# Query latent weights loaded and scaled later, squares issued one block sooner, in a three-branch decoder layer on eight cores

## The chip, the cores and the metric

The kernel runs on all 8 cores of one Trainium2 chip, two dies of four cores. No core sends anything to another. The metric is the device time of the slowest core in microseconds. In the text PE is TensorE, DVE is VectorE, ACT is ScalarE, POOL is GpSimd (which here only issues transfers) and SP the engine that issues the rest of the transfers.

## What is computed

One decoder layer on x of 8192 tokens by 2048 features, cut to what matters here:

```python
h = rmsnorm(x, g_pre)
u, v, z_a, c_q, c_kv, k_rope, z_b, q_m, z_m = split(h @ w_in)
y_a = chunked_spatial_gating(u, v, ...) * silu(z_a)
y_b = latent_attention(c_q, c_kv, k_rope, ...) * silu(z_b)   # q from rmsnorm(c_q), k and v from rmsnorm(c_kv)
y_m = memory_attention(q_m, mem, ...) * silu(z_m)
merged = sum_n sigmoid(h @ w_gate_n + b_n) * (y_n @ w_branch_n)
out = x + rmsnorm(merged @ w_out, g_post)
```

## The kernel before

Each core owns 1024 tokens (eight blocks of 128) and computes all branches for them. The latent keys of all 8192 tokens it computes itself, so that no core needs another's.

The first 390 us are that latent phase: 16 tiles of 512 tokens, `for u in range(16)` with `tile_main(u)`. The list ORDER says which 512 tokens a tile holds; where that number n is even the tile also has a block of own tokens (`own`), for which the query latent c_q is needed too. A tile's x comes as 16 feature chunks by 512 tokens in bf16, 2 MB, into one of two buffers (`xa`, u % 2); the load for tile u+2 is issued by POOL after tile u and waits for the buffer. For each block b of 128 tokens PE multiplies the x of that block with `wca` (512 columns of c_kv at L517 and 64 of k_rope at L518, 16 chunks each, in four quarters q). For an own block it multiplies with `wcq` (512 columns of c_q, L515, 16 chunks); the slot for this stands after block 3 in tile u=2 and after block 0 in the others. Both weights are first scaled by g_pre, feature by feature, by DVE (`scale_w`, L424); `wcq` is loaded by one transfer of 2 MB, named wcQ. `lat_out` copies a block's product out of its PSUM bank (DVE, L524) and squares it with a running sum (ACT, L525); the banks rotate over four.

The norm of x needs the squares of x. ACT makes them in four quarters of four chunks, `sq`: quarter 0 at L504, quarters 1 to 3 at L542 (in the first two tiles all at L504). At the end of the tile PE sums over the features with matmuls against ones: L558 for own tiles (128 columns, 16 matmuls) and L566 (one column, 64 matmuls). Both read all four quarters. DVE and ACT then make the reciprocals (L569 to L576), scale the blocks (L578) and turn k_rope (L585 to L590). `tile_tail(u - 1)` transposes the previous tile's latents (PE at L606, L613 and L631); ACT at L617 and L622 and DVE at L619 and L635 copy them out. It stands after block 1 of the tile. Between the tiles DVE also makes the sine and cosine tables for the own tokens in five portions (`qops`, L438 to L479), the last of which ends on ACT (L449, L452).

Every engine runs its instructions in the order of the program. `Sched` finds the waits from the names that an instruction reads and writes: one name is one thing, and a reader waits for its last writer. All sixteen instructions of `scale_w` on `wcq` write the one name "wcQ".

Behind the latent phase come the attention of 16 heads and the other branches.

Of the kernel before, what the change touches and what calls it, by code (L numbers as in the profile page):

```python
# [5 lines left out]
F32 = mybir.dt.float32  # L6
BF16 = mybir.dt.bfloat16
I32 = mybir.dt.int32
AF = mybir.ActivationFunctionType
# [248 lines left out]
def build():  # L258
# [8 lines left out]
    wcQ_d = dt("wcQ", [P, 16, 512], F32, kind="ExternalInput").ap()  # L267
# [28 lines left out]
    def v3(kb, a, b, dtype=BF16):  # L296
        return v2(kb, a * b, dtype).rearrange("p (a b) -> p a b", a=a)

    def place(name, kb, nkb):
        sc.place(name, (int(kb * 1024), int(nkb * 1024)))  # L300
# [4 lines left out]
    def pregs(b, n=2):  # L305
        return tuple("ps%d" % (b + i) for i in range(n))
# [47 lines left out]
    def rot(name, n):  # L354
        v = cnt_[name] % n
        cnt_[name] += 1
        return v
# [59 lines left out]
        sc.dma("pool", ldx, "xa0_%d" % q, 1, writes=(("xa", 0, q),))  # L417
    sc.dma("pool", lambda h, sem: h.dma_start(out=ident[:], in_=ident_d[:, :]).then_inc(sem, 16), "ident", 1, writes=("ident",))
    load_xa(1, 4)
    sc.dma("pool", lambda h, sem: h.dma_start(out=wcq[:, :, :], in_=wcQ_d[:, :, :]).then_inc(sem, 16), "wcQ", 1, writes=("wcQ",))  # L420

    def scale_w(ks, w_, reg):
        for k in ks:
            sc.add("dve", lambda h, k=k: h.tensor_scalar(out=w_[:, k, :], in0=w_[:, k, :], scalar1=small[:, SM_GPRE + k:SM_GPRE + k + 1],  # L424
                                                       scalar2=None, op0=ALU.mult), reads=(reg, "small"), writes=(reg,))
# [67 lines left out]
    def tile_main(u):  # L493
# [34 lines left out]
        if u < NQ:  # L528
            banks = [rot("mb", 4) for _ in range(4)]
            for q in range(4):  # L530
                for b in range(4):
                    lat(b, banks[b], q, 0)
                if u == 1 and q == 2:
                    tile_tail(0)
            for b in range(4):
                lat_out(b, banks[b])
            for op in tops[-2:] if u == 0 else ():
                op()
        else:
            for b in range(4):  # L540
                if b > 0:
                    sc.add("act", lambda h, b=b: h.activation(out=sq[:, 4 * b:4 * b + 4, :], in_=xt[:, 4 * b:4 * b + 4, :], func=AF.Square),  # L542
                           reads=(("xa", xb_, b),), writes=(("sq", b),))
                accs = [(b, 0)] + ([(4, 1)] if own and b == (3 if u == NQ_ else 0) else [])
                for slot, is_q in accs:
                    bank = rot("mb", 4)
                    for q in range(4):
                        lat(0 if is_q else b, bank, q, is_q)
                    lat_out(slot, bank)
                if b == 1:  # L550
                    tile_tail(u - 1)
# [105 lines left out]
        place(("pT", i), 153 + 2 * i, 2)  # L657
    rt1 = v2(143, 512, F32)
    place("rt1", 143, 2)
    maskb = v3(161, 8, 128)  # L660
    place("maskb", 161, 2)
    on = [v3(163 + i, 3, 128) for i in range(2)]
# [195 lines left out]
    for u in range(16):  # L858
        if u == 0:
            tile_main(0)  # L860
            sc.dma("pool", lambda h, sem: h.dma_start(out=tri[:], in_=tri_d[:, :]).then_inc(sem, 16), "tri", 1, writes=("tri",))
        else:
            tile_main(u)
        if u + 2 < 16:
            load_xa(u + 2, 1)
        if u == 1:
            scale_w(range(16), wcq, "wcQ")
        if u == 2:
            wsh.prefetch()
        if 1 <= u < 6:  # L870
            for op in qops[3 * (u - 1):3 * u]:
                op()
# [40 lines left out]
    def scale_stg(k):  # L913
        i = 8 + k % 2 if k < 8 else k - 8
        sc.add("dve", lambda h: h.scalar_tensor_tensor(out=hT(k), in0=stg[i], scalar=small[:, SM_GPRE + k:SM_GPRE + k + 1],
                                                     in1=rstd_o, op0=ALU.mult, op1=ALU.mult), reads=(("stg", i), "rstd_o", "small"), writes=(("hT", k),))

    MSC = float(512.0 ** -0.5)
    pl_z = []
    for c in range(16):  # L920
# [31 lines left out]
    for k in range(16):  # L952
        place(("ym", k), 32 + 2 * k, 2)

    def mixed(hd, wh, wr):
        a = q_units(hd, wh, wr)
        out = []
        for t in range(6):
            out += a[2 * t:2 * t + 2] + tile_units(t, wh, wr)
        return out  # L960
# [5 lines left out]
    for g, s in enumerate(all_steps):  # L966
        i, hd = s["i"], s["hd"]
        if i == n_ab and hd + 1 < NHEAD:
            whn, wrn = head_weights()
            fill = mixed(hd + 1, whn, wrn)  # L970
            done, span_, base = 0, n_c, n_ab
        elif i == 0:
            if hd > 0:
                fill = []
                for t in range(6, 16):
                    fill += tile_units(t, whn, wrn)
            done, span_, base = 0, n_ab - 1, 0
        if hd == NHEAD - 1:
            if i == 0:
                wsz.prefetch(2)  # L980
            if i == n_ab:
                for k in range(8, 16):
                    load_stg(k)
                wsz.prefetch(6)
                sc.dma("pool", lambda h, sem: h.dma_start(out=v2(189, 4096), in_=memT[:, :]).then_inc(sem, 16), "memn", 1, writes=("memn",))
            if i >= n_ab + 5 and i - n_ab - 5 < 8:
                scale_stg(8 + i - n_ab - 5)
        if hd == 0 and i >= 4 and i < 12:
            sl = slice((i - 4) * 128, (i - 3) * 128)
            sc.add("dve", lambda h, sl=sl: h.reciprocal(out=rstd_o[:, sl], in_=rstd_o[:, sl]), reads=("rstd_o",), writes=("rstd_o",))  # L990
        if 1 <= hd < 9:
            if i == 0:
                load_stg(hd - 1)
            if i == n_ab:
                scale_stg(hd - 1)
        if g + 1 < len(all_steps):
            emit_qk(all_steps[g + 1])
            emit_exp(all_steps[g + 1])
        emit_min(s)
        goal = min(len(fill), -(-len(fill) * (i - base + 1) // span_))  # L1000
        while done < goal:
            fill[done]()
            done += 1
        if i == per_head - 1:
            fill, done = [], 0
        if g in pend:
            pend.pop(g)()
        for s in ([all_steps[g - 1]] if g else []) + ([s] if g + 1 == len(all_steps) else []):
            ob = emit_pv(s)
            if s["last"]:  # L1010
                pend[g + 2] = emit_final(s, ob)
    for g in sorted(pend):
        pend[g]()


    def next_pair():
        return 2 * rot("pp", 3)

    def single():
        return 6 + rot("sg", 2)  # L1020

    def proj(ws, act3, act_regs, parts=(range(16),)):
        w, wr = ws.next()
        w3 = w.rearrange("p (k c) -> p k c", k=16)
        b = next_pair()
        for ks in parts:
            sc.add("pe", lambda h, ks=ks: mm32(b, w3, act3, h, ks), reads=(wr,) + tuple(act_regs[ks.start:ks.stop]), writes=pregs(b))
        return b

    def mem_k(c):  # L1030
        w, wr = wsz.next()
# [439 lines left out]
```

## Time and profile before

| | |
|---|---|
| median of 3 runs | 3503.81 us |
| lowest and highest | 3240.55 and 3646.15 us |
| the profiled execution | 3240.4 us |
| its span (core 4, the slowest) | 3238.5 us |
| PE busy | 3136.9 us, 97% of the span |
| DVE, ACT, POOL busy | 1181.8, 1020.9, 154.0 us |
| chain that ended last | PE 91%, DVE 3%, DMA 3%, issue 1%, ACT 1% |
| mean granted clock of PE | 0.988 of full |

The page cuts the span in 40 slices of 81 us; a digit is the busy share in tenths. These are the slices of PE and of the DMA engines:

```profile
PE   5999999999999999999999998999999999999998
DMA  9555300000000000000047785245443444444485
```

The first slice is the one in which PE is half busy and the DMA engines are full.

### The profile page before, as it was taken

The numbers are of one execution on the slowest core, as the hardware profiler recorded it, in microseconds if no ns is written. First come the engines' busy times: TensorE is split into PE (matmuls) and PEld (weight loads), VectorE is DVE, ScalarE is ACT, GpSimd is POOL, SyncE is SP. The second block draws the span as 40 slices with busy tenths as digits, with TensorE's granted clock in tenths as the row PEclk, the third lists the DMA queues.
The fourth block names the chain that finished last, engine by engine and source line by source line (L and its number), as shares of the span: only waits on it lengthen the run. The fifth ranks groups of instructions, "written<-read, shape, count | busy, mean of one in ns | idle before, by whom it ended". The sixth has DMA issues, their size and how long they took to land.

```text
span 3238.5 us, 61861 instructions; the slowest of 8 cores (3231.2 to 3238.5 us)
## 1 busy us (share of the span) xinstructions
PE 3136.9 (97%) x25408; PEld 1926.5 (59%) x25408; DVE 1181.8 (36%) x2246; ACT 1020.9 (32%) x1211; POOL 154.0 (5%) x292
## 2 busy tenths in 40 slices
PE   5999999999999999999999998999999999999998
PEld 3555577777777777777775444444444444444443
DVE  5444454444444444444451004326143111111115
ACT  3565444444444444444442111111110000000012
POOL 1000000000000000000001110000000000000010
PEclk8999999999999999999999999999999999999999
DMA  9555300000000000000047785245443444444485
GB/s 164 97 99 89 66 8 15 15 15 15 15 15 8 8 8 8 8 8 8 16 102 119 130 135 87 46 85 98 74 81 67 76 75 78 78 75 76 78 169 156
DMA packets 49811, 208.08 MB, mean 64 GB/s; under 512 B 5888, under 2 KB 6016, under 8 KB 46336
## 3 DMA queue, kind: packets, MB, share of 16 engines
q0 software_dynamic: 41472, 174.15, 32.0%
q1 hardware_dynamic: 8064, 29.99, 3.3%
q8 instruction: 207, 3.39, 0.4%
q14 instruction: 68, 0.56, 0.1%
HBM read 369.85 MB, written 8.39 MB: 117 GB/s over the span
## 4 chain that ended last, share of the span: by engine, by line
PE 91%; DVE 3%; DMA 3%; issue 1%; ACT 1%; POOL 0%; DVEq 0%; SPq 0%; ACTq 0%; POOLq 0%
PE ps L312 24%; PE ps L1355 10%; PE ps L828 8%; PE ps L786 8%; PE ps L792 8%; PE ps L762 7%; PE ps L742 7%; PE ps L517 4%; PE ps L1407 3%; PE ps L1232 3%; DMA AR<-xaT 2%; PE ps L1141 2%; PE ps L713 1%; PE ps L1087 1%; PE ps L1038 1%
## 5 line engine op out<-in xcount | busy, mean ns | idle before, releaser
L804 ACT ACTIVATE AR<-ps 128x768 bf16<-128x768 f32 (+1 forms) x656 | 603.6, 920 | 668.7 <-PE ps L792 595.8
L312 PE MATMUL ps<-AR 128*128 128x512 bf16 x3584 | 788.3, 380 | 1.8 <-DVE AR L1179 1.8
L312 PEld LDWEIGHTS ps<-AR 128*128 128x128 bf16 x3584 | 350.2, 98 | 421.7 <-issue 5.0
L828 PE MATMUL ps<-AR 128*128 128x129 bf16 x4608 | 373.2, 221 | 8.2 <-DVE AR L767 5.2
L786 PE MATMUL ps<-AR 128*128 128x256 bf16 (+2 forms) x2176 | 358.6, 279 | 1.8 <-DVE AR L728 0.9
L792 PE MATMUL ps<-AR 128*128 128x256 bf16 (+2 forms) x2176 | 358.4, 279 | 0.0
L828 PEld LDWEIGHTS ps<-AR 128*128 128x128 bf16 x4608 | 303.5, 98 | 73.7 <-issue 10.5
L1355 PE MATMUL ps<-AR 128*128 128x512 bf16 x1536 | 340.9, 380 | 0.0
L517 PE MATMUL ps<-AR 128*128 128x512 bf16 x1024 | 268.1, 391 | 35.1 <-DMA AR<-xaT 35.1
L762 PE MATMUL ps<-AR 128*128 128x128 bf16 x4096 | 289.8, 220 | 4.6 <-DVE AR L585 3.7
L762 PEld LDWEIGHTS ps<-AR 128*128 128x128 bf16 x4096 | 259.9, 98 | 56.9 <-issue 6.9
L742 PE MATMUL ps<-AR 128*128 128x512 bf16 x1024 | 284.0, 380 | 1.9 <-DVE AR L746 1.9
L746 DVE CAST AR<-ps 128x512 bf16<-128x512 f32 x256 | 176.7, 690 | 254.0 <-PE ps L742 254.0
L1355 PEld LDWEIGHTS ps<-AR 128*128 128x128 bf16 x1536 | 150.8, 98 | 181.8 <-issue 2.1
L323 POOL DMA_DIRECT2D AR<-wts x256 | 135.7, 532 | 2567.9 <-PE ps L828 1266.9
L767 DVE CAST AR<-ps 128x512 bf16<-128x512 f32 x256 | 177.5, 693 | 219.2 <-PE ps L762 213.2
L1336 ACT ACTIVATE AR<-ps,smallc 128x1024 f32<-128x1024 f32 x48 | 53.5, 1114 | 604.4 <-PE ps L312 604.4
L792 PEld LDWEIGHTS ps<-AR 128*128 128x128 bf16 x2176 | 198.8, 98 | 54.6
L518 PE MATMUL ps<-AR 128*128 128x64 bf16 x1024 | 200.6, 196 | 0.0
L517 PEld LDWEIGHTS ps<-AR 128*128 128x128 bf16 x1024 | 102.7, 100 | 161.3 <-issue 49.9
L786 PEld LDWEIGHTS ps<-AR 128*128 128x128 bf16 x2176 | 173.5, 98 | 9.4 <-issue 2.7
L1361 DVE TENSOR_TENSOR AR<-ps,AR 128x1024 f32<-128x1024 f32 x32 | 39.2, 1225 | 375.3 <-PE ps L1355 375.3
(158 smaller groups left out, 2317.6 us busy)
## 6 DMA issues: line engine op xcount, KB each, us to landing
AR<-wts POOLq DMA_DIRECT2D x256, 512.0 KB, 5.1
AR<-xaT POOLq DMA_DIRECT2D x14, 2048.0 KB, 15.5
AR<-xoT SPq DMA_DIRECT2D x16, 512.0 KB, 4.8
AR<-xo SPq DMA_DIRECT2D x8, 1024.0 KB, 10.7
y<-AR SPq DMA_DIRECT2D x16, 512.0 KB, 6.7
AR<-xaT POOLq DMA_DIRECT2D x8, 512.0 KB, 29.8
AR<-rows SPq DMA_DIRECT2D x12, 256.0 KB, 5.7
AR<-wcA POOLq DMA_DIRECT2D x4, 576.0 KB, 16.9
```

Source lines behind the costliest of these rows:

```text
L312: ins = h.matmul(ps[:, out_pair_b + half, :], w3[:, k, :], act3(k)[:, half * 512:(half + 1) * 512], start=(k == 0), stop=(k == 15))
L517: h.matmul(ps[:, bank, :], xs, wca[:, k, 0:512], start=(k == 0), stop=(k == 15))
L518: ins = h.matmul(ps[:, kr, b * 64:(b + 1) * 64], xs, wca[:, k, 512:576], start=(k == 0 and (u >= NQ or b == 0)), stop=(k == 15), skip_grou ...
L742: ins = h.matmul(ps[:, b, :], wh[:, k, 256:384], ckvn[:, k, t * 512:(t + 1) * 512], start=(k == 0), stop=(k == 3))
L746: sc.add("dve", lambda h: h.tensor_copy(out=kT[:, t * 512:(t + 1) * 512], in_=ps[:, b, :]), reads=pregs(b, 1), writes=(("kT", t),))
L762: ins = h.matmul(ps[:, b, bi * 128:(bi + 1) * 128], ckvn[:, k, blk * 128:(blk + 1) * 128], wh[:, k, 384:512], start=(k == 0), stop=(k == 3))
L767: sc.add("dve", lambda h: h.tensor_copy(out=vaug[:, t * 4:(t + 1) * 4, 0:128], in_=ps[:, b, :].rearrange("p (a b) -> p a b", a=4)), reads= ...
L786: h.matmul(ps[:, sb + r, i * n:(i + 1) * n], kT[:, kb * 128:(kb + 1) * 128], q_[:, c0:c1], start=(i == 0), stop=False, skip_group_check=True)
L792: ins = h.matmul(ps[:, sb + r, i * n:(i + 1) * n], kpe2[:, kb * 128:(kb + 1) * 128], r_[:, c0:c1], start=False, stop=True, skip_group_chec ...
L804: sc.add("act", lambda h: h.activation(out=pT[pt][:, :, 0:w], in_=ps[:, sb:sb + 2, 0:w], func=AF.Exp), reads=pregs(sb), writes=(("pT", pt),))
L828: ins = h.matmul(ps[:, ob, o:o + 129], pT[pt][:, r, i * n + (j - s["jl"]) * 128:i * n + (j - s["jl"] + 1) * 128], vaug[:, kb, :], start=(k ...
L1355: ins = h.matmul(ps[:, b2 + half, :], w3[:, k, :], yfn(k)[:, half * 512:(half + 1) * 512], start=(k == 0), stop=(k == 15))
```

## The change

Three things in the diff act, and a few don't. The load of wcQ leaves the head of the program and is issued after the load for u=2. The sixteen scaling instructions leave the place after tile 1 and stand inside tile 2, right ahead of the query product. In the tiles from u=2 on the squares of quarters 1, 2 and 3 are issued in blocks 0, 1 and 2 and no longer in blocks 1, 2 and 3. The rest (a constant NEARLY of 8 in the place of the number 8, two helpers moved up in the text, arguments of `proj` that no call uses, a name rt0 that no instruction uses) leaves every engine's order as it was.

```diff
     load_xa(1, 4)
-    sc.dma("pool", lambda h, sem: h.dma_start(out=wcq[:, :, :], in_=wcQ_d[:, :, :]).then_inc(sem, 16), "wcQ", 1, writes=("wcQ",))
...
             for b in range(4):
-                if b > 0:
-                    sc.add("act", lambda h, b=b: h.activation(out=sq[:, 4 * b:4 * b + 4, :], in_=xt[:, 4 * b:4 * b + 4, :], func=AF.Square),
-                           reads=(("xa", xb_, b),), writes=(("sq", b),))
+                for q in ((1,), (2,), (3,), ())[b]:
+                    sc.add("act", lambda h, q=q: h.activation(out=sq[:, 4 * q:4 * q + 4, :], in_=xt[:, 4 * q:4 * q + 4, :], func=AF.Square),
+                           reads=(("xa", xb_, q),), writes=(("sq", q),))
                 accs = [(b, 0)] + ([(4, 1)] if own and b == (3 if u == NQ_ else 0) else [])
                 for slot, is_q in accs:
+                    if is_q and u == NQ_:
+                        scale_w(range(16), wcq, "wcQ")
                     bank = rot("mb", 4)
...
         if u + 2 < 16:
             load_xa(u + 2, 1)
-        if u == 1:
-            scale_w(range(16), wcq, "wcQ")
+        if u == 0:
+            sc.dma("pool", lambda h, sem: h.dma_start(out=wcq[:, :, :], in_=wcQ_d[:, :, :]).then_inc(sem, 16), "wcQ", 1, writes=("wcQ",))
```

On POOL, from the four quarters of x for u=1 on to the loads of weights, stood before:

```order
L406 DMA AR<-xaT 128x2048 x4
L420 DMA AR<-wcQ 128x8192
L861 DMA trib<-tri 128x128
L406 DMA AR<-xaT 128x8192 x3
L323 DMA AR<-wts 128x2048 x2
```

and now:

```order
L406 DMA AR<-xaT 128x2048 x4
L864 DMA trib<-tri 128x128
L406 DMA AR<-xaT 128x8192
L870 DMA AR<-wcQ 128x8192
L406 DMA AR<-xaT 128x8192 x2
L323 DMA AR<-wts 128x2048 x2
```

The whole loads (128x8192) are those of u=2, 3 and 4; wcQ moved behind the first of them.

On DVE, from the end of tile 1 to the statistics of tile 2, stood before (the scaling is L424 x16, a block's copy L524, the copies of the previous tile's transposes L619):

```order
L590 TENSOR_TENSOR AR<-AR 128x8x32 x2
L424 TENSOR_SCALAR AR<-AR,smallc 128x512 x16
L479 TENSOR_SCALAR AR<-AR,smallc 128x1024
L438 TENSOR_SCALAR AR<-AR 128x1024
L524 COPY AR<-ps 128x512 x2
L619 TENSOR_SCALAR AR<-ps,smallc 128x512 x2
L524 COPY AR<-ps 128x512 x3
L569 TENSOR_SCALAR stat<-ps 128x4
```

and now (the lines are one lower or higher, since the text moved):

```order
L591 TENSOR_TENSOR AR<-AR 128x8x32 x2
L478 TENSOR_SCALAR AR<-AR,smallc 128x1024
L437 TENSOR_SCALAR AR<-AR 128x1024
L523 COPY AR<-ps 128x512 x2
L620 TENSOR_SCALAR AR<-ps,smallc 128x512 x2
L523 COPY AR<-ps 128x512 x2
L423 TENSOR_SCALAR AR<-AR,smallc 128x512 x16
L523 COPY AR<-ps 128x512
L570 TENSOR_SCALAR stat<-ps 128x4
```

The sixteen moved behind the copies of four blocks, ahead of the copy of the query product.

On ACT, tile 3 (an own tile, so that two L525 stand in block 0) was before:

```order
L504 ACTIVATE AR<-AR 128x2048
L525 ACTIVATE AR,stat<-AR 128x512 x2
L542 ACTIVATE AR<-AR 128x2048
L525 ACTIVATE AR,stat<-AR 128x512
L617 ACTIVATE AR<-ps,smallc 128x512 x2
L622 ACTIVATE AR<-ps 128x512
L542 ACTIVATE AR<-AR 128x2048
L525 ACTIVATE AR,stat<-AR 128x512
L542 ACTIVATE AR<-AR 128x2048
L525 ACTIVATE AR,stat<-AR 128x512
```

and is now:

```order
L503 ACTIVATE AR<-AR 128x2048
L541 ACTIVATE AR<-AR 128x2048
L524 ACTIVATE AR,stat<-AR 128x512 x2
L541 ACTIVATE AR<-AR 128x2048
L524 ACTIVATE AR,stat<-AR 128x512
L618 ACTIVATE AR<-ps,smallc 128x512 x2
L623 ACTIVATE AR<-ps 128x512
L541 ACTIVATE AR<-AR 128x2048
L524 ACTIVATE AR,stat<-AR 128x512 x2
```

Each square (128x2048) moved ahead of the L525 that it stood behind, and three of them now stand ahead of the tail of the previous tile (L618, L623), where two stood.

## Rows read from the trace of the kernel before

**Rows 1.** The page's head: span, and the range of the cores.

```profile
span 3238.5 us, 61861 instructions; the slowest of 8 cores (3231.2 to 3238.5 us)
```

**Rows 2.** The chain that ended last, its start: start us, us, what.

```profile
5.35 28.75 DMA AR<-xaT
...
39.15 35.06 DMA AR<-xaT
```

**Rows 3.** Timeline of POOL: start us, us, instruction, [idle before <-releaser].

```profile
9.33 0.60 POOL L420 DMA_DIRECT2D AR<-wcQ  x1
...
57.55 0.53 POOL L406 DMA_DIRECT2D AR<-xaT  x1 [17.87 <-PE ps L518]
```

**Rows 4.** Issues up to 70 us (median landing us); a stretch's busy us, clock, DMA share.

```profile
AR<-xaT POOLq DMA_DIRECT2D x2, 2048.0 KB, 31.6
...
AR<-wcQ POOLq DMA_DIRECT2D x1, 2048.0 KB, 51.0
...
60.40:74.30 13.90, 0.00 (x0) 0.00 (x0) 10.78 (x31) 0.48 (x3) 0.00 (x0) 0.52 1.02 168
```

**Rows 5.** Timeline of PE: a start after idling, starts of u=2 and u=3.

```profile
27.28 0.58 PE L517 MATMUL ps<-AR 128*128 128x512 bf16 x1 [2.68 <-DMA AR<-xaT]
...
74.57 0.58 PE L517 MATMUL ps<-AR 128*128 128x512 bf16 x1 [16.16 <-DMA AR<-xaT]
...
98.99 0.38 PE L517 MATMUL ps<-AR 128*128 128x512 bf16 x1
```

**Rows 6.** Waits of PE, 75 to 410 us (total, times, longest); two in the timeline.

```profile
PE ps L566 <- ACT AR L542: 7.5, 6, 3.2
...
PE ps L558 <- ACT AR L542: 2.5, 2, 1.5
...
144.02 1.85 PE L566 MATMUL ps<-ones,AR 128*128 128x1 bf16 x64 [3.23 <-ACT AR L542]
...
276.62 1.74 PE L566 MATMUL ps<-ones,AR 128*128 128x1 bf16 x64 [0.50 <-ACT AR L542]
```

**Rows 7.** Timeline of PE: first matmuls of u=5 and u=11, four of u=15.

```profile
145.73 0.59 PE L517 MATMUL ps<-AR 128*128 128x512 bf16 x1
...
279.46 0.61 PE L517 MATMUL ps<-AR 128*128 128x512 bf16 x1
...
365.25 0.61 PE L517 MATMUL ps<-AR 128*128 128x512 bf16 x1
...
365.74 0.61 PE L517 MATMUL ps<-AR 128*128 128x512 bf16 x1
...
368.88 0.38 PE L517 MATMUL ps<-AR 128*128 128x512 bf16 x1
...
369.13 0.38 PE L517 MATMUL ps<-AR 128*128 128x512 bf16 x1
```

**Rows 8.** Timeline of DVE: the scaling of wcq, the copy of block 3 of u=2.

```profile
66.05 7.25 DVE L424 TENSOR_SCALAR AR<-AR,smallc 128x512 bf16<-128x512 bf16 x16
...
93.31 0.69 DVE L524 COPY AR<-ps 128x512 f32<-128x512 f32 x1 [3.23 <-PE ps L518]
```

**Rows 9.** Timeline of ACT in u=4, and the first L525 of u=5.

```profile
133.58 0.63 ACT L525 ACTIVATE AR<-AR 128x512 bf16<-128x512 f32 x1 [6.53 <-DVE AR L524]
...
139.03 1.91 ACT L542 ACTIVATE AR<-AR 128x2048 bf16<-128x2048 bf16 x1
...
141.98 1.89 ACT L542 ACTIVATE AR<-AR 128x2048 bf16<-128x2048 bf16 x1
...
158.10 0.61 ACT L525 ACTIVATE AR<-AR 128x512 bf16<-128x512 f32 x1
```

**Rows 10.** The end of u=5 on PE: core 4 (first row), core 5 (the rest).

```profile
169.09 1.05 PE L558 MATMUL ps<-AR,ones 128*128 128x128 bf16 x16 [1.01 <-ACT AR L542]
...
170.29 1.05 PE L558 MATMUL ps<-AR,ones 128*128 128x128 bf16 x16 [2.95 <-ACT AR L542]
...
172.81 0.59 PE L517 MATMUL ps<-AR 128*128 128x512 bf16 x1
```

More of the change, by code:

```diff
@@ L659, in build @@
     place("rt1", 143, 2)
+    rt0 = v2(179, 512, F32)
+    place("rt0", 179, 2)
     maskb = v3(161, 8, 128)
@@ L916, in scale_stg @@
                                                      in1=rstd_o, op0=ALU.mult, op1=ALU.mult), reads=(("stg", i), "rstd_o", "small"), writes=(("hT", k),))
+    NEARLY = 8
     MSC = float(512.0 ** -0.5)
@@ L953, in build, with next_pair, single, proj @@
         place(("ym", k), 32 + 2 * k, 2)
+    def next_pair():
+        return 2 * rot("pp", 3)
+    def single():
+        return 6 + rot("sg", 2)
+    def proj(ws, act3, act_regs, parts=(range(16),), b=None, later=None):
+        w, wr = ws.next(0 if later is None else 3)
+        w3 = w.rearrange("p (k c) -> p k c", k=16)
+        b = next_pair() if b is None else b
+        for ks in parts:
+            if later is not None and ks.start > 0:
+                later.append(lambda ks=ks: sc.add("pe", lambda h: mm32(b, w3, act3, h, ks), reads=(wr,) + tuple(act_regs[ks.start:ks.stop]), writes=pregs(b)))
+                continue
+            sc.add("pe", lambda h, ks=ks: mm32(b, w3, act3, h, ks), reads=(wr,) + tuple(act_regs[ks.start:ks.stop]), writes=pregs(b))
+        return b
     def mixed(hd, wh, wr):
@@ L981, in build @@
             if i == n_ab:
-                for k in range(8, 16):
+                for k in range(NEARLY, 16):
                     load_stg(k)
-                wsz.prefetch(6)
+                wsz.prefetch(NEARLY - 2)
                 sc.dma("pool", lambda h, sem: h.dma_start(out=v2(189, 4096), in_=memT[:, :]).then_inc(sem, 16), "memn", 1, writes=("memn",))
-            if i >= n_ab + 5 and i - n_ab - 5 < 8:
-                scale_stg(8 + i - n_ab - 5)
+            if i >= n_ab + 5 and i - n_ab - 5 < 16 - NEARLY:
+                scale_stg(NEARLY + i - n_ab - 5)
         if hd == 0 and i >= 4 and i < 12:
@@ L990, in build @@
             sc.add("dve", lambda h, sl=sl: h.reciprocal(out=rstd_o[:, sl], in_=rstd_o[:, sl]), reads=("rstd_o",), writes=("rstd_o",))
-        if 1 <= hd < 9:
+        if 1 <= hd < 1 + NEARLY:
             if i == 0:
@@ L1013, in build @@
         pend[g]()
[L1016 to L1028, printed above, removed]
     def mem_k(c):
```

## The prediction, made before the changed kernel was timed

> **What bounds the kernel now.** I read the page's head first: the eight cores end within 7.3 us of each other, so what holds on the slowest, core 4, holds for all [rows 1]. PE is busy for 97% of the span and is 91% of the chain that ended last, so a change is worth what it takes out of PE's idle time or adds to it. The chain of waits shows the first idle stretch: two transfers of x, of 28.75 us and 35.06 us [rows 2]. The second, issued at 39.15, is the x of the third tile (u=2). POOL issues wcQ, the query latent weights, at 9.33 [rows 3]. wcQ lands 51.0 us later, at 60.3; this x lands at 74.2. The DMA engines are full from 60.4 to 74.3 [rows 4]. So the x of u=2 is not slow, it stands behind wcQ in one queue: its 2 MB take 74.2 - 60.3 = 13.9 us. PE has nothing from 58.4 on and starts u=2 at 74.57, after 16.16 us of idling [rows 5].
>
> The second kind of idle time is the end of a tile. The matmuls at L558 and L566 read all four square quarters, and from u=3 to the last tile PE waits eight times for a square made at L542, 7.5 + 2.5 = 10.0 us [rows 6]. Behind some of these waits a tile's first 128x512 matmuls start 0.48 us apart, where they start 0.24 us apart otherwise [rows 7]. That is the lower of PE's two clock levels (1.2 and 2.4 GHz). 7 to 8 matmuls at 0.24 us too much are 1.7 us each time. Core 4 has four such stretches after u=2; rows 7 show starts of three, at 145.73, at 279.46 and around 365.
>
> **The change, part by part.** *wcQ behind x.* POOL now waits for the first x buffer (39.15), issues x of u=2, then wcQ. The queue is full either way, so x moves up by wcQ's time. That is 13.9 us by the x behind it. The other bound: from the end of the first x, 5.35 + 28.75 = 34.1, to 60.3 two loads of 2 MB pass (x of u=1 in four parts, and wcQ), 13.1 us each [rows 2, 4]. I take 13.3, near the one that has wcQ in it: PE starts u=2 at 61.3 instead of 74.57. wcQ lands near 74.3, where x landed before. The x of u=3 is issued at 57.55 as before [rows 3] and stands behind both, in a queue with the same bytes. Two 2 MB loads have a median of 31.6 us and the first took 35.06, so it landed 28.1 us after its issue, at 85.7 [rows 2, 4]: ten us ahead of its use. What POOL issues later waits for buffers, not for this.
>
> *The scaling.* Its 16 instructions took DVE 7.25 us from 66.05 on [rows 8], inside PE's 16.16 us, and cost nothing. Now they stand in u=2 between the copy of block 3 and the copy of the query product. The query product (L515, 16 matmuls) reads wcQ, and all 16 instructions write one name, so it waits for the last. The copy they stand behind needs PE's block 3: it starts at 93.31, 0.1 us after PE's last matmul of that block. So nothing hides them. PE idles 0.1 + 0.6 (copy) + 7.25 + 0.15 (hand over, an estimate from the 0.1 above) = 8.1 us. Queued behind the query product are L558, L566 and all of u=3, so the whole stream moves. The squares are done by then, and wcQ has landed (74.3) before block 3 ends (93.2 - 13.3 = 79.9), so the load adds nothing. After 2.68 us of idling PE was at the low level at 27.28 [rows 5], so it will be after 8.1 us: another 1.7 us. Sum: -13.3 + 8.1 + 1.7 = -3.5 us.
>
> The Trainium skill's "VectorE: DVE Perf Modes" (section on the TRN2 errata) prices a VectorE instruction from SBUF to SBUF at 58 cycles plus the elements over the mode's factor at 0.96 GHz: for 512 elements in the fourfold mode 0.19 us, for sixteen 3.1 us, an estimate by which this part would come to -7.6. The trace has 7.25 us for these very instructions (0.45 each, each waiting for the one before), and I go by the trace.
>
> *Squares one block sooner.* Squares 1, 2 and 3 of a tile move one block up. ACT has room for the first: ahead of the first L525 of u=4 it is idle for 6.53 us, waiting for DVE's copy [rows 9]. The last square then starts where the third started: in u=4 at 139.03 instead of 141.98. It ends near 140.9, PE is ready at 144.02 - 3.23 = 140.8, and 0.3 us of 3.23 stay [rows 6, 9]. The step back is 2.9 us in the other tiles too (a square, an L525 and its readout), more than any other wait of core 4 (2.5 us over two at L558, 7.5 - 3.2 = 4.3 over five at L566). u=5 is the exception. There ACT comes late from a sine table, and L525 follows at 158.10 with no idle time. One more square ahead pushes L525, the tail of u=4 (L617, L622) and all behind it back by 1.9 us, and the last square ends only some 0.5 us sooner. Its wait is 1.01 us on core 4, where u=5 began at the low clock level, but 2.95 on core 5, where it didn't [rows 10]. If core 4's stretch at 145.73 goes, u=5 waits like core 5's, 2.95 - 0.5 = 2.4. So 0.3 + 2.4 of 10.0 stay: -7.2 us.
>
> *The clock.* Every low stretch follows a wait, of 3.23 us at 144.02 and of 0.50 at 276.62 [rows 6]. No tile end without a wait has one: u=3 begins at 98.99 at the full level [rows 5]. All four should go, and one come behind u=5, as on core 5 at 172.81: 3 x 1.7 = 5.1 us. The two ends are 0 (all stay, the one-column matmuls of L566 being the cause and not the wait) and -6.8 (none comes). I take -5.1, since the starts without a wait are clean. The sum is -3.5 - 7.2 - 5.1 = -15.8. Behind the tiles no engine's order changes, and PE is 9 tenths busy there, so the gain is carried to the end. 3240.4 us of the profiled execution less 15.8 is 3224.6. That execution is at the lowest of the runs shown; their median, 3503.8, is 8% above it. The forecast is for an execution like the profiled one.
>
> **Rivals.**
> *A, the low stretches stay.* A wait of 0.50 us is enough for the one at 279.46, so the wait itself may not be what decides, and L566 stands in every tile. Then -3.5 - 7.2 = -10.7: 3229.7. For it speaks how short that wait is, against it every clean start.
> The Trainium skill's "TensorE: Matmul & The Clock Gate" (HAM oscillation) has idle waits between bursts of matmuls throttle PE again, each time anew; by it the new 8.1 us wait costs its stretch. The starts at 27.28 and 74.57 agree.
> *B, x doesn't come sooner.* If outstanding transfers shared the engines and did not follow each other, x and wcQ would both land near 74.2. The stall stays: 8.1 + 1.7 - 7.2 - 5.1 = -2.5: 3237.9. Against it: both were outstanding from 39.15, and x took 13.9 us behind wcQ.
> *C, slower: the early square delays ACT's tail in every tile.* That needs less than 1.9 us of idle time ahead of the first L525. L617 and with it DVE's copies come 1.9 us later, and PE, which needs the banks, waits for them in 13 tiles instead of for squares: 24.7 - 3.5 = +21.2: 3261.6. u=5 has no idle time, which speaks for it; u=4 has 6.53 us, and a bank is wanted again only four products on. It decides from 3.5 / 13 = 0.3 us a tile.
> *D, the stall isn't there* (PE starts the query product before the last scaling, or DVE scales before the copy). The order and the one name forbid it. -13.3 - 7.2 - 5.1 = -25.6: 3214.8.
>
> **From this to the numbers.** Forecast 0.60, A 0.22, B 0.07, C 0.06, D 0.05. The likeliest alone: 3219 to 3229 (u=5's wait between 0.5 and 2.4 us, x by 13.1 or 13.9, one clock stretch more or less, and 2 us either way for cores that differ). Towards B above and D below the range is 3214 to 3238. A measurement of this kernel tells about 2%, 65 us, from no change, and no case comes near it: faster 0.01, same 0.97, slower 0.02 (C with a second delay).
>
> **What would show it.** PE's idle time ahead of u=2 near 3 us and its start at 61.3: the load. A new wait of 8 us for the scaling ahead of the query product, with slow matmuls behind it: the stall. u=3 beginning at 95.5: their sum. Of the waits for squares only u=5's left, with at most 0.3 us in u=4: the squares. Full level at the starts of all tiles from u=3 but u=6: the clock. I am wrong if x lands near 74, if ACT's tail comes later in tiles other than u=5, or if low stretches stand behind tile ends without a wait.

## The result, and the profile after

The changed kernel takes 3225.6 us in the median of nine runs; set against the kernel before in turns on one chip, the ratio is 0.9952, with an interval of 0.9938 to 0.9966. That is 15.6 us less than 3241, and lies within the 2% called no change. Some executions of either kernel take longer, most of them by 1% to 18% at a lower granted clock on one die or both, and the ratios, as well as the times given for the runs below, leave them out. The forecast was 3224.6 us, with a gain of 15.8. A second series of the changed kernel gave 0.9950.

The head of the page after:

```profile
span 3222.8 us, 61858 instructions; the slowest of 8 cores (3213.5 to 3222.8 us)
```

The slowest core is now core 3, 15.7 us below the slowest of before [rows 1]. But the cores lie further apart: the eight spans have a mean of 3217.5 us, where those of before have 3236.2, so the mean fell by 18.7. What this difference means is said further below.

POOL's timeline and the issues up to 70 us (median landing in us) answer to [rows 3, 4]:

```profile
40.08 0.53 POOL L406 DMA_DIRECT2D AR<-xaT  x1 [30.20 <-ACT AR L524]
40.60 0.54 POOL L870 DMA_DIRECT2D AR<-wcQ  x1
58.48 0.53 POOL L406 DMA_DIRECT2D AR<-xaT  x1 [17.34 <-PE ps L517]
...
AR<-xaT POOLq DMA_DIRECT2D x2, 2048.0 KB, 23.2
...
AR<-wcQ POOLq DMA_DIRECT2D x1, 2048.0 KB, 31.9
```

In the chain that ended last the x of u=2 now takes 20.68 us instead of 35.06 [rows 2]:

```profile
40.08 20.68 DMA AR<-xaT
```

So the x of u=2 lands at 60.8, wcQ at 40.60 + 31.9 = 72.5, and the x of u=3, whose landing time is 2 x 23.2 - 20.7 = 25.7 us, at 84.2.

PE's timeline at the places that the prediction speaks of (core 3; start us, us, instruction, idle before and releaser):

```profile
61.11 0.59 PE L516 MATMUL ps<-AR 128*128 128x512 bf16 x1 [1.78 <-DMA AR<-xaT]
...
88.86 6.11 PE L514 MATMUL ps<-AR 128*128 128x512 bf16 x16 [8.10 <-DVE AR L423]
...
97.30 0.38 PE L516 MATMUL ps<-AR 128*128 128x512 bf16 x1
...
137.74 1.74 PE L567 MATMUL ps<-ones,AR 128*128 128x1 bf16 x64 [0.29 <-ACT AR L541]
...
161.81 1.54 PE L559 MATMUL ps<-AR,ones 128*128 128x128 bf16 x16 [2.06 <-ACT AR L541]
...
164.90 0.59 PE L516 MATMUL ps<-AR 128*128 128x512 bf16 x1
```

The 16.16 us ahead of u=2 [rows 5] have become 1.78; a new wait of 8.10 stands ahead of the query product (L514); u=4's wait is 0.29 instead of 3.23 [rows 6]; u=5's is 2.06. The cause of the new wait is in DVE's timeline: the sixteen scaling instructions take 7.25 us as in [rows 8], but start when the copy of block 3 is done:

```profile
80.86 0.69 DVE L523 COPY AR<-ps 128x512 f32<-128x512 f32 x1 [3.23 <-PE ps L517]
81.47 7.25 DVE L423 TENSOR_SCALAR AR<-AR,smallc 128x512 bf16<-128x512 bf16 x16
```

The waits of PE from 75 to 400 us (total us, times, longest) show what is left:

```profile
PE ps L514 <- DVE AR L423: 8.1, 1, 8.1
PE ps L765 <- DVE AR L586: 3.7, 1, 3.7
PE ps L559 <- ACT AR L541: 2.1, 1, 2.1
...
PE ps L567 <- ACT AR L541: 0.3, 1, 0.3
```

Eight waits for a square, 10.0 us [rows 6], have become two, 2.4 us. L765 belongs to what follows the sixteen tiles, and so do the two rows left out.

### The profile page after: what moved, and what is told of

It reads as the page before. It is cut to its first block, busy times and chain, and to the rows that moved or that the text cites. A ratio compares the mean times of both kernels' runs of the same rounds, so it can differ in the third digit from the quotient of the medians.

```text
span 3222.8 us, 61858 instructions; the slowest of 8 cores (3213.5 to 3222.8 us)
## 1 busy us (share of the span) xinstructions
PE 3135.9 (97%) x25408; PEld 1926.4 (60%) x25408; DVE 1180.4 (37%) x2246; ACT 1021.2 (32%) x1211; POOL 153.3 (5%) x292
## 4 chain that ended last, share of the span: by engine, by line
PE 94%; DVE 2%; DMA 2%; issue 1%; ACT 1%; POOL 0%; DVEq 0%; SPq 0%; ACTq 0%; POOLq 0%
PE ps L312 24%; PE ps L1362 10%; PE ps L831 8%; PE ps L789 8%; PE ps L795 8%; PE ps L765 7%; PE ps L745 7%; PE ps L516 6%; PE ps L1414 3%; PE ps L1239 3%; PE ps L1148 2%; DMA AR<-xaT 2%; PE ps L716 1%; PE ps L514 1%; PE ps L1094 1%
## 5 line engine op out<-in xcount | busy, mean ns | idle before, releaser
L765 PE MATMUL ps<-AR 128*128 128x128 bf16 x4096 | 289.8, 220 | 4.6 <-DVE AR L586 3.7
L765 PEld LDWEIGHTS ps<-AR 128*128 128x128 bf16 x4096 | 259.8, 98 | 56.9 <-issue 6.9
## 6 DMA issues: line engine op xcount, KB each, us to landing
AR<-xaT POOLq DMA_DIRECT2D x14, 2048.0 KB, 15.7
```

The source lines that it names most:

```text
L765: ins = h.matmul(ps[:, b, bi * 128:(bi + 1) * 128], ckvn[:, k, blk * 128:(blk + 1) * 128], wh[:, k, 384:512], start=(k == 0), stop=(k == 3))
```

## A finer measure than the time: where the tiles end

One or two us of a part are hard to see in times of 3225 us, all the more as the time is that of the slowest of eight cores. The traces have a better mark: after the last tile every core waits once, 3.7 us, for DVE's L586 (L585 before). The matmul behind this wait was read on all eight cores of each kernel. On core 3, after:

```profile
378.48 1.86 PE L765 MATMUL ps<-AR 128*128 128x128 bf16 x16 [3.73 <-DVE AR L586]
```

The mean of the eight starts is called the tiles' end below, each from one profiled execution (differences are taken before rounding):

| kernel | tiles' end, mean (lowest to highest), us | against before | time, ratio to before | interval |
|---|---|---|---|---|
| before | 393.8 (391.2 to 397.3) | | 1 | |
| changed | 375.8 (373.1 to 378.5) | -18.0 | 0.9952 | 0.9938 to 0.9966 |
| changed, second series | 377.2 (373.9 to 379.3) | -16.6 | 0.9950 | 0.9932 to 0.9967 |
| e1 load part alone | 390.5 (386.8 to 392.9) | -3.3 | 0.9994 | 0.9983 to 1.0005 |
| e2 squares part alone | 378.0 (374.5 to 381.1) | -15.8 | 0.9958 | 0.9943 to 0.9973 |
| e3 no scaling | 367.6 (365.5 to 369.3) | -26.2 | 0.9917 | 0.9898 to 0.9937 |
| e4 load late, scaling early | 374.2 (370.4 to 376.8) | -19.5 | 0.9945 | 0.9925 to 0.9964 |
| e5 another tile third | 373.8 (372.0 to 376.3) | -20.0 | 0.9943 | 0.9923 to 0.9962 |
| e6 sine later | 373.6 (370.7 to 376.0) | -20.2 | 0.9938 | 0.9918 to 0.9957 |
| e7 four names | 371.7 (370.3 to 374.0) | -22.1 | 0.9935 | 0.9912 to 0.9957 |
| e8 e5 and e6 | 370.0 (368.9 to 371.2) | -23.7 | 0.9928 | 0.9909 to 0.9948 |
| e9 four names, spread, sine later | 364.7 (363.4 to 366.1) | -29.0 | 0.9912 | 0.9895 to 0.9929 |

Two executions of the changed kernel differ by 1.4 us in this mean, which is its uncertainty as far as the runs show it.

## The experiments

The diffs are against the changed kernel. First the same kernel once more, as a yardstick (no edit):

> The changed kernel once more, on the same chip as the run beside it: 3224 to 3226, and 15 us under the kernel before.

It gave 0.9950, 0.0002 from the first series, with a median of 3224.3 us. The slowest core of the profiled execution is core 2, where it was core 3.

**e1, the load part alone.** The squares go back to their old places.

```diff
-                for q in ((1,), (2,), (3,), ())[b]:
+                for q in ((), (1,), (2,), (3,))[b]:
```

> The changed kernel with its squares put back in their old blocks: only the load of wcQ behind x and the scaling inside tile 2 are left of the change. Theory of the record: -13.3 (x comes sooner) + 8.1 (PE waits for the sixteen scalings) + 1.7 (low clock level behind it) = -3.5 us against the kernel before, about 3237. PE starts u=2 at 61.3, waits 8.1 us ahead of its query product, and the eight waits for squares (10 us together) and the low stretches behind them are there as before. Rival: the parts are not additive, the squares wait less here because the stream stands differently, and more than 3.5 us are gained.

The time cannot be told from before (0.9994, interval up to 1.0005), the tiles' end is 3.3 us earlier, against 3.5 forecast. The waits for squares are back, 7.1 to 10.2 us by core (waits of PE, 75 to 400 us, core 5, the core with the least):

```profile
PE ps L514 <- DVE AR L423: 8.1, 1, 8.1
PE ps L559 <- ACT AR L541: 4.4, 2, 2.9
...
PE ps L567 <- ACT AR L541: 2.7, 5, 0.8
```

and with them the low level. The start of a tile on core 0, whose L567 had waited 0.50 us:

```profile
277.49 0.52 PE L516 MATMUL ps<-AR 128*128 128x512 bf16 x1
...
278.35 0.61 PE L516 MATMUL ps<-AR 128*128 128x512 bf16 x1
```

So the load part neither gives nor takes more than a few us, and the low stretches belong to the squares.

**e2, the squares part alone.** wcQ is issued and scaled where it was before the change.

```diff
     load_xa(1, 4)
+    sc.dma("pool", lambda h, sem: h.dma_start(out=wcq[:, :, :], in_=wcQ_d[:, :, :]).then_inc(sem, 16), "wcQ", 1, writes=("wcQ",))
...
-                    if is_q and u == NQ_:
-                        scale_w(range(16), wcq, "wcQ")
...
-        if u == 0:
-            sc.dma("pool", lambda h, sem: h.dma_start(out=wcq[:, :, :], in_=wcQ_d[:, :, :]).then_inc(sem, 16), "wcQ", 1, writes=("wcQ",))
+        if u == 1:
+            scale_w(range(16), wcq, "wcQ")
```

> The kernel before with only the squares issued one block sooner. Theory: of 10 us of waits for squares 2.4 to 2.7 stay, and three low clock stretches go: -7.2 - 5.1 = -12.3 us against the kernel before, about 3228. PE starts u=2 at 74.5 after 16 us of idling as before. Rival A of the record (the low stretches come from the one-column matmuls and not from the waits): -7.2 only, about 3233, and low stretches at the starts of u=9, 11 and 15.

Nearly the whole gain: 0.9958, 13.6 us of 3241, and 15.8 us at the tiles' end, against 12.3 forecast. By the times the two parts add up: 1.9 + 13.6 = 15.5, of 15.6 for both. By the tiles' end 3.3 + 15.8 = 19.1, where both together gave 18.0 and 16.6; the rest is of the size of the two executions' difference. Its waits (core 2) show the old stall for x, and the squares' waits at the numbers of the changed kernel (2.1 us at L558, and 0.3 at L566):

```profile
PE ps L517 <- DVE AR L424: 15.0, 1, 15.0
...
PE ps L558 <- ACT AR L542: 2.1, 1, 2.1
```

The name L424 as releaser of the 15.0 us is inferred; the x of u=2 ends this wait, as in [rows 5].

**e3, the price of the scaling alone.** `scale_w` of wcq is left out, so the query latents are computed with unscaled weights; all else stays.

```diff
                 for slot, is_q in accs:
-                    if is_q and u == NQ_:
-                        scale_w(range(16), wcq, "wcQ")
                     bank = rot("mb", 4)
```

> The changed kernel without the sixteen scaling instructions on wcq (the query latent weights stay unscaled, a part of the computation is left out). It takes away what PE waits for in u=2. Theory: the wait of 8.1 us and its low stretch of 1.7 us go and nothing takes their place, about 9.8 us under the changed kernel, 3214. Rival: wcQ or the x of u=3 (landing near 86) is what would be waited for next, and only part of the 9.8 us comes back.

0.9917 against 0.9952: 11 us, where the interval of the one ratio is some 6 us to either side and that of the other 4.5; by the tiles' end 367.6 against 376.5 (the mean of the two executions of the changed kernel), 8.9 us. The forecast for stall and its low stretch was 9.8. There is no wait ahead of the query product. So the whole of the new wait is the sixteen instructions in front of it, and neither wcQ's landing nor anything else holds the product. The rival named before this run is seen too, in small: with the stall gone, PE waits 1.7, 1.1 and 1.7 us for the x of u=3 on cores 1, 2 and 4, and comes to u=3 behind its x on the other five.

**e4, the load late but the scaling early.** DVE scales behind tile 1, as before, while wcQ comes behind the x of u=2.

```diff
                 for slot, is_q in accs:
-                    if is_q and u == NQ_:
-                        scale_w(range(16), wcq, "wcQ")
...
         if u == 0:
             sc.dma("pool", lambda h, sem: h.dma_start(out=wcq[:, :, :], in_=wcQ_d[:, :, :]).then_inc(sem, 16), "wcQ", 1, writes=("wcQ",))
+        if u == 1:
+            scale_w(range(16), wcq, "wcQ")
```

> The changed kernel with the scaling put back behind tile 1, so that only its place in DVE's order differs. DVE then waits for wcQ (74.3) from 66 on and scales until 81.5, with the copies of the first four token blocks of u=2 behind it. Theory: PE does its four blocks in four banks, waits about 2.3 us for the first bank, then about 5 us at the tile's end for the last square, since ACT stands behind DVE's copies: against the changed kernel's 8.1 + 1.7 us about 2 to 3 us less, 3221 to 3222. Rival: PE hides most of it and the gain against the changed kernel is 7 us or more, or the tail of tile 1 holds PE at block 1 and it is slower than the changed kernel.

Some 2 us better than the changed kernel, by the ratio as at the tiles' end (374.2 against 376.5), as expected, though two executions of one kernel differ by 1.4 us; the time is 3222.3 us. DVE (core 4) now waits for wcQ, and everything of u=2 queues behind the scaling:

```profile
73.19 7.26 DVE L423 TENSOR_SCALAR AR<-AR,smallc 128x512 bf16<-128x512 bf16 x16 [6.73 <-DMA AR<-wcQ]
...
81.82 1.28 DVE L523 COPY AR<-ps 128x512 f32<-128x512 f32 x2
```

The copies of the first blocks, which free the banks, come at 81.82, and PE waits for them and, at the tile's end, for a square that ACT makes late. Waits of PE, 75 to 400 us, core 4:

```profile
PE ps L557 <- ACT AR L541: 4.2, 2, 2.2
PE ps L514 <- DVE AR L523: 3.8, 1, 3.8
```

3.8 and 2.1 take the place of the 8.1 (the other 2.1 at L557 is u=5's, as ever). The row also shows wcQ's landing, 73.19, next to the forecast's 74.3. Part of the stall is thus owed to where the sixteen instructions stand, but not most of it: as long as wcQ lands at 73 and its scaling is one piece of 7.3 us, DVE can't serve the banks beside it.

**e5, another tile third.** The third tile is not an own one, so that the query product comes a tile later, and the scaling is split in two, 8 behind the copy of block 2 and 8 behind that of block 3.

```diff
-    ORDER = [1, 3, 0, 2, 5, 4, 7, 6, 9, 8, 11, 10, 13, 12, 15, 14]
+    ORDER = [1, 3, 5, 0, 2, 4, 7, 6, 9, 8, 11, 10, 13, 12, 15, 14]
...
-                    if is_q and u == NQ_:
-                        scale_w(range(16), wcq, "wcQ")
...
+                if b >= 2 and u == NQ_:
+                    scale_w(range(8 * b - 16, 8 * b - 8), wcq, "wcQ")
```

> The changed kernel with tiles in the order 1, 3, 5, 0, 2, 4, ... so that u=2 has no own block, and with the sixteen scalings in two groups behind the copies of blocks 2 and 3 of u=2. The query product that needs them comes in u=3 behind its first block, about 3.9 us after that tile's start (77 + 8). Theory: the scaling ends near 84 and PE wants it near 85, so the 8.1 us wait and its low stretch go without a successor: about 9.8 us under the changed kernel, 3215. DVE's statistics of u=2 come about 3 us later, which may leave PE a wait of 1 to 2 us for a square at the end of u=3. Rival: the load of wcQ (74) plus DVE's lateness is what PE waits for in u=3, and half of the gain or more is lost.

This missed: 3221.5 us, not 3215. The stall for the scaling is gone, but u=2 without the query product is some 5 us shorter, and PE comes to u=3 before its x. On core 3:

```profile
84.83 0.58 PE L516 MATMUL ps<-AR 128*128 128x512 bf16 x1 [2.86 <-DMA AR<-xaT]
```

All eight cores have this wait, up to 7.1 us on core 6, and behind it the low level on each: a granted clock of 0.73 on core 3 from 84.8 to 94.8. The prediction had the x of u=3 land at 85.7, ten us ahead of its use. Here it lands between 84.6 and 88.6; the ten us were there only because the stall filled them. **A second bound lay hidden under the stall**: without the stall and with a shorter tile, the load queue holds PE until u=3 can start at 84.8 to 89.3 us.

**e6, the sine later.** What remains of the squares' waits is u=5's, for which the prediction blamed the sine's place ahead of u=5 in ACT's queue. The two last operations of the query's preparation go behind block 3 of u=5.

```diff
                 if b == 1:
                     tile_tail(u - 1)
+                if b == 3 and u == 5:
+                    for op in qops[-2:]:
+                        op()
...
         if 1 <= u < 6:
-            for op in qops[3 * (u - 1):3 * u]:
+            for op in qops[:-2][3 * (u - 1):3 * u]:
                 op()
```

> The changed kernel with the two sine table activations for the own tokens (ACT) taken from behind tiles 4 and 5 and put behind block 3 of tile 5. It tests why u=5 keeps its wait. Theory: ACT comes late in u=5 from these and their table load; without them it has idle time ahead of its first L524, the square moved ahead of it costs nothing, and the wait of 2.06 us at the end of u=5 goes, with the low clock stretch behind it that four of eight cores show: 2.1 to 3.8 us under the changed kernel, 3221 to 3222.5, and no core has a low stretch between u=3 and the last tile. Rival: the low stretch stays, since L567 alone makes it, or the waits move to u=6, whose statistics now stand behind the activations.

3220.1 us and 373.6 at the tiles' end, 2.9 us before the changed kernel's. In the changed kernel ACT (core 3) has this ahead of u=5's squares:

```profile
147.56 1.28 ACT L448 ACT_TABLE_LOAD   x1 [6.90 <-DVE AR L445]
148.86 1.15 ACT L448 ACTIVATE AR<-AR,stat 64x1024 f32<-64x1024 f32 x1
...
153.51 0.61 ACT L524 ACTIVATE AR<-AR 128x512 bf16<-128x512 f32 x1
```

The 6.90 us of waiting for DVE's L445 are what makes ACT late, and the table and the sine's 2.4 us come on top; two squares of 1.9 us each follow, then L524 without a gap. With the sine moved, PE has no wait at L562 (L559 of the changed kernel) on any core. What is new is a small wait, on core 6:

```profile
PE ps L617 <- DVE AR L594: 0.8, 1, 0.8
```

And no low stretch stands between u=3 and the last tile on any of the eight cores, although L570, the one-column matmuls, still stands at every tile's end:

```profile
161.15 1.74 PE L570 MATMUL ps<-ones,AR 128*128 128x1 bf16 x64
...
163.00 0.38 PE L516 MATMUL ps<-AR 128*128 128x512 bf16 x1
...
163.24 0.38 PE L516 MATMUL ps<-AR 128*128 128x512 bf16 x1
```

**e7, four names.** Each quarter of wcq has its own name, so that the query product waits for four scalings at a time, not for all sixteen.

```diff
-    place("wcQ", 98, 16)
+    for q in range(4):
+        place(("wcQ", q), 98 + 4 * q, 4)
...
-            sc.add("pe", mm, reads=(("xa", xb_, q), "wcQ" if is_q else ("wcA", q)), ...
+            sc.add("pe", mm, reads=(("xa", xb_, q), ("wcQ", q) if is_q else ("wcA", q)), ...
...
-                        scale_w(range(16), wcq, "wcQ")
+                        for q in range(4):
+                            scale_w(range(4 * q, 4 * q + 4), wcq, ("wcQ", q))
```

> The changed kernel with one name for each quarter of wcq where there was one name for the whole, so that a quarter of the query product waits for four scalings and not for sixteen. It tests how much of the stall is the one name. Theory: the first wait is 0.1 + 0.6 + 1.8 + 0.15 = 2.7 us, three more of about 1 us each follow, and the product ends one quarter (0.9 us) behind the last scaling, where it now ends a whole product, part of it at the low clock level (5.2 us), behind it: 3.5 to 4.3 us under the changed kernel, 3220 to 3221. Rival: DVE's scaling sets the end and PE's clock falls all the same for a longer time, and less than 2 us are gained.

3219.2 us, and 371.7 at the tiles' end, 4.8 less than the changed kernel. PE on core 0:

```profile
84.34 1.02 PE L515 MATMUL ps<-AR 128*128 128x512 bf16 x3 [2.59 <-DVE AR L424]
85.98 1.02 PE L515 MATMUL ps<-AR 128*128 128x512 bf16 x4 [0.62 <-DVE AR L424]
```

(two more like the second follow, at 87.63 and 89.28.) 2.59 + 3 x 0.62 = 4.5 us of waiting for the scaling instead of 8.1, and here all of it at the full level: four matmuls in 1.02 us. So it is on cores 0, 1, 2 and 5. On cores 3, 4, 6 and 7 the clock falls at this place all the same; core 3:

```profile
84.10 4.32 PE L515 MATMUL ps<-AR 128*128 128x512 bf16 x12 [2.59 <-DVE AR L424]
```

There the slower matmuls fill the waits between the quarters, and the last quarter starts 4.94 us after the first (at 89.04), just as on core 0 (89.28). The scaling sets the pace, and the low level costs nothing at this place. The row of core 0 settles what rival D only excluded by reading the code: the one name is what makes the product wait for the last instruction.

**e8, e5 and e6 together** (both diffs).

> Both edits of the two runs before: the other order of tiles with the scaling in u=2, and the two sine activations behind block 3 of tile 5. Theory: the gains add, 9.8 + 2.1 to 3.8 us under the changed kernel, about 3211 to 3213. Rival: they overlap, since the wait at the end of u=5 stands behind what u=3 leaves, and it is not below the first of the two.

3217.4 us, again above what was expected, and for e5's reason: the x of u=3 comes late here too, with a low stretch behind it; core 0:

```profile
87.48 0.26 PE L517 MATMUL ps<-AR 128*128 128x64 bf16 x1 [4.51 <-DMA AR<-xaT]
87.55 0.61 PE L516 MATMUL ps<-AR 128*128 128x512 bf16 x1
```

Against e5 it is 3.8 us less at the tiles' end, which is the sine's part, as in e6.

**e9, four names, the scaling spread, the sine later.** The third tile stays an own one. Quarters 0 and 1 are scaled behind the copy of block 2, 2 and 3 behind that of block 3. (e7's and e6's diffs, and this.)

```diff
                     if is_q and u == NQ_:
-                        scale_w(range(16), wcq, "wcQ")
+                        for q in (2, 3):
+                            scale_w(range(4 * q, 4 * q + 4), wcq, ("wcQ", q))
...
+                if b == 2 and u == NQ_:
+                    for q in (0, 1):
+                        scale_w(range(4 * q, 4 * q + 4), wcq, ("wcQ", q))
```

> The changed kernel with four names for wcq, the first eight scalings behind the copy of block 2 of u=2 (where wcQ has landed and DVE has nothing to do), the last eight behind the copy of block 3, and the two sine activations behind block 3 of tile 5. u=2 keeps its own block. Theory: the first half of the query product waits for nothing, the second ends one quarter behind the last scaling, 1.4 us later than without any wait; with the wait of u=5 gone too it is 8 + 3 us under the changed kernel, 3213 to 3214. Rival: the scaling ahead of block 3's copy delays it (DVE would be busy until 80.3) and wcQ lands later than 76, which makes a wait of 2 us or more, 3216 and over.

3212.3 us, ratio 0.9912: 28 us less than before and some 13 less than the changed kernel, and the best of all runs here; 364.8 at the tiles' end, 11.8 less than the changed kernel. Waits and DVE's timeline (core 3):

```profile
PE ps L515 <- DVE AR L424: 1.5, 2, 0.9
```

```profile
77.38 0.69 DVE L524 COPY AR<-ps 128x512 f32<-128x512 f32 x1 [0.94 <-PE ps L518]
77.99 3.37 DVE L424 TENSOR_SCALAR AR<-AR,smallc 128x512 bf16<-128x512 bf16 x8
81.30 0.69 DVE L524 COPY AR<-ps 128x512 f32<-128x512 f32 x1
81.91 3.37 DVE L424 TENSOR_SCALAR AR<-AR,smallc 128x512 bf16<-128x512 bf16 x8
```

The first eight fit between two copies, since PE needs 3.9 us for a block: DVE's second copy starts 3.92 us after the first, and so costs nothing. The second eight are half covered by the product's first quarters. u=3 starts at 88.8 here. The two whole x loads have a median of 24.3 us; the first landed at 62.2, 21.7 after its issue at 40.55, so the other, issued at 58.94, took 26.9 and landed at 85.9. So some 3 us are left to gain at this place before the load queue holds PE, which bounds it.

## Which step of the prediction failed, and what of it held

The mechanisms held: the queue, the stall, the waits for squares, and low stretches that come with waits. **The step that failed is the clock's term, -5.1 us.** It took the low stretches of core 4, four of 1.7 us each with three to go, for those of every core ("what holds on the slowest, core 4, holds for all"). The runs show -6.9 us in the mean of the eight cores, with stretches that differ in number and length from core to core. The same fixed 1.7 us was too small behind the stall on the slowest core, where 2.5 were lost. That the total still came out within 0.2 us is luck, as is worked out below.

**The queue (right).** x follows wcQ in one queue and does not share with it: u=2 starts at 61.11 on core 3 (60.9 to 62.8 on the eight), 61.3 was forecast. Rival B, in which x stays at 74, is refuted. The x of u=3 was forecast for 85.7 and came at 84.2; that this cost nothing was right, but for a reason that the prediction did not give (e5).

**The stall (right).** 8.1 forecast, 8.10 to 8.12 on all eight cores, and e3 shows that it is the scaling's alone. Rival D is refuted.

The Trainium skill's "VectorE: DVE Perf Modes" (section on the TRN2 errata) would have had the sixteen at an estimated 3.1 us, which was weighed ahead of the result. The rows have 7.25 for sixteen and 3.37 for eight that follow one another: the trace doesn't agree, and the measurement decides.

**The load part's sum (right on the mean).** -3.5 was forecast, for core 4. That core begins u=3 at 95.17 instead of 98.99, 3.8 us sooner. Over eight cores, L567 of u=2 starts at 94.3 in the mean instead of at 98.0: 3.7 sooner. e1 has 3.3 at the tiles' end. On core 3, the slowest, it was 98.17 to 97.30, 0.9 only, and the 1.8 us between 97.30 and the forecast's 95.5 can be read off: its low stretches are longer. Windows of the changed kernel on core 3 (busy PE, PEld, DVE, ACT, POOL, granted clock, DMA share, GB/s):

```profile
61.00:74.00 13.00, 12.89 (x95) 6.72 (x96) 6.97 (x17) 8.18 (x11) 0.00 (x0) 0.78 1.01 172
...
88.00:98.00 10.00, 9.14 (x101) 5.00 (x102) 1.57 (x5) 0.72 (x2) 1.58 (x3) 0.70 0.04 8
```

A clock of 0.78 over 13 us is 2.9 us lost at the start of u=2. The same sum over before's first 14 us of u=2 on core 4, at a clock of 0.88, gives the 1.7. Where 1.7 was forecast behind the stall, the sixteen matmuls of L514 took 6.11 us; a tile later, at the full level, they take 3.62:

```profile
143.25 3.62 PE L514 MATMUL ps<-AR 128*128 128x512 bf16 x16
```

That is 2.5 us too much. The longer stretch at u=2 is worth 1.0 (from its first matmul to the copy of block 3 it is 19.75 us, where before it was 93.31 - 74.57 = 18.74), the one behind the stall 0.8 over the forecast, and the start at 61.11 gives 0.2 back: 1.6 of 1.8. **What was mis-sized in this part is the fixed 1.7 us for a low stretch.** Behind the stall it is 1.8 to 1.9 on cores 1, 2, 4 and 7 (5.41 to 5.48 us for the sixteen), 2.4 to 2.5 on the other four, and at the start of u=2 it runs from 2.9 on core 3 to nothing on cores 1 and 6, whose granted clock is 1.00 from 61 to 74.

**The squares (right; 7.2 forecast).** Two waits of 2.4 us in all are left on core 3, of eight and 10.0 on core 4 of before: 7.6. Over the eight cores it is 2.37 in the mean instead of 9.15, 6.8 less; core 4, from which 7.2 was forecast, had more waits for squares than most. u=4 has 0.29 (0.3 forecast), u=5 has 2.06 (2.4). The other tiles have none, so rival C, ACT's tail delayed in every tile, is refuted. e6 shows that u=5's exception is the sine, as argued.

**The clock (right in kind; its size is the step that failed).** -5.1 was forecast: of four low stretches three go. Of all tile starts from u=3 on, only u=6's is at the low level after the change, and only on cores 0, 3, 5 and 6; on cores 1, 2, 4 and 7 there is none. Before, the cores have 4 to 6 each, and not all of one length. The forecast was made from core 4, which has four. On core 0 of before the 10 us behind u=5 run at the low level nearly throughout, over 4.5 us lost (columns as above):

```profile
171.00:181.00 10.00, 9.40 (x106) 6.12 (x108) 3.70 (x13) 5.62 (x8) 0.53 (x1) 0.52 0.79 129
```

Take, for each core, half of the time that the granted clock stands at the low level from the start of u=3 to the last tile's end, without PE's idle time in it. Before, that is 8.56 us in the mean of the eight (8.0 on core 4, 6.8 on four others, up to 11.5); in the changed kernel it is 1.71 (3.4 on cores 0, 3, 5 and 6, nothing on the rest). The term was thus 6.9 us and not 5.1. Squares and clock together were to give 12.3; e2 measured 13.6 in the time and 15.8 at the tiles' end. Rival A, that the low stretches stay, is refuted by the starts of the changed kernel and of e6, and e1 shows the reverse: the waits back, the low stretches back.

**Why the sum fits so well.** Partly by luck. The mean of the spans fell by 18.7 us, the tiles' end by 18.0 and 16.6, up to 2.9 us more than the forecast's 15.8; in the second series the mean of the spans fell by 16.2. The time is that of the slowest core, and the slowest core of the changed kernel is one that still has a low stretch behind u=5: cores 0, 3, 5, 6 end at 3219.1 to 3222.8 us, the other four at 3213.5 to 3216.5. In the second series five cores have the stretch and end at 3219.5 to 3223.1 us, the other three at 3216.6 to 3218.0. The prediction did put this stretch into its sum, as on core 5 of before [rows 10]; that it holds for some cores only (four and five of eight), and that the maximum over eight picks it, was not seen. The parts as measured in the mean are 3.7 for the load, 6.8 for the squares and 6.9 for the clock, 17.3 us before rounding, of which the slowest core shows 15.6. A too small clock term and a metric that hides part of the gain cancelled.

**The carry to the end (right).** From the tiles' end to the span's end core 3 of the changed kernel has 3222.8 - 378.5 = 2844.3 us; core 4 of before 3238.5 - 393.2 = 2845.3. What is gained in the tiles isn't given back.

## What to carry to other kernels

In the full queue here the order of issue was the order of landing (60.8 and 72.5 us for x and wcQ, 74.2 and 60.3 before): a load that was wanted late and stood in front of one that was wanted soon cost its whole duration, and moving it is worth that, less whatever its consumers now lack in cover. Moved work should be cut by its consumers: sixteen instructions under one name in front of a product cost 8 us, the same sixteen under four names and in two pieces between copies 1.5. Before counting a slack (here the ten us of the x of u=3), ask whether it stays when the wait ahead of it is taken away.

## What the runs showed of the hardware that was not expected

A low stretch has no fixed length, and the length of a wait alone doesn't decide whether one comes. In the changed kernel 1.78 us of idling ahead of u=2, behind the 1.74 us of one-column matmuls, are followed by the low level on core 3, 1.39 us on core 1 are not:

```profile
61.68 0.38 PE L516 MATMUL ps<-AR 128*128 128x512 bf16 x1 [1.39 <-DMA AR<-xaT]
```

Nor are 1.97 us at the same place on core 2 of e3:

```profile
59.94 0.38 PE L516 MATMUL ps<-AR 128*128 128x512 bf16 x1 [1.97 <-DMA AR<-xaT]
```

And the clock need not fall at once. On core 3 of e9 the first matmuls behind 2.77 us of idling are still 0.24 us apart, and less than 1 us later they are 0.48 us apart:

```profile
62.56 0.38 PE L517 MATMUL ps<-AR 128*128 128x512 bf16 x1 [2.77 <-DVE stat L578]
...
64.21 0.61 PE L517 MATMUL ps<-AR 128*128 128x512 bf16 x1
```

In e7 2.59 us of idling with 128x512 matmuls on both sides go with the low level on four cores and not on the other four. The same wait of 2.06 to 2.10 us in u=5 of the changed kernel is followed by it on four cores and not on the other four. In e1 0.50 us ahead of the one-column matmuls are enough on core 0. What tells these apart the runs don't show; it stays open.

The Trainium skill's "TensorE: Matmul & The Clock Gate" (A second HAM failure mode) tells of a kernel in which short idle times between groups of matmuls come so often that the clock goes back and forth between its two levels. The trace agrees in that 0.50 us ahead of the one-column matmuls can be enough; that such an idle time need not be followed by the low level is shown by the 1.97 us on core 2 of e3.
